# The output stage of a streaming encoder: tiles transposed before they are scaled, token sums as columns

**Trace summary.** One profiled execution on the slowest core, in us unless ns is written; L12 is line 12 of the kernel. 1 busy time (PEld: TensorE's weight loads), 2 busy tenths in 40 slices (PEclk: granted clock), 3 DMA queues, 4 the chain that ended last, 5 costly groups with the idle time before them and its releaser, 6 DMA issues. The chain is left out here.

```text
span 4048.7 us, 65942 instructions
## 1 busy us (share of the span) xinstructions
PE 3752.1 (93%) x28034; PEld 3540.9 (87%) x28034; DVE 2023.0 (50%) x2705; ACT 691.8 (17%) x1079; POOL 949.8 (23%) x777
## 2 busy tenths in 40 slices
PE   6999967887888999999999999989998999999997
PEld 5999956776557999999999999988888999999996
DVE  4543645653783553434434644337755544343346
ACT  2000124442531010000000224024420100000001
POOL 4222211110012242222322422220003322223221
PEclk8999989996988999999999999999979999999998
DMA  6455431000422111111111123232231111111111
GB/s 192 168 178 178 167 79 30 21 21 13 105 58 82 33 47 42 40 44 31 52 42 31 56 99 122 88 101 85 79 99 52 42 36 47 37 39 50 37 39 60
DMA packets 380145, 285.62 MB, mean 71 GB/s; under 512 B 18115, under 2 KB 361665, under 8 KB 373806
## 3 DMA queue, kind: packets, MB, share of 16 engines
q1 hardware_dynamic: 363856, 237.28, 19.7%
q10 hardware_dynamic: 15966, 45.51, 2.9%
q0 software_dynamic: 128, 0.00, 0.2%
HBM read 223.47 MB, written 59.29 MB: 70 GB/s over the span
## 5 line engine op out<-in xcount | busy, mean ns | idle before, releaser
L667 PE MATMUL ffn_acc<-hH,ffn_wH 128*128 128x384 f32 (+1 forms) x2112 | 716.2, 339 | 13.1 <-DVE hL L528 13.0
L667 PE MATMUL ffn_acc<-hL,ffn_wH 128*128 128x384 f32 (+1 forms) x2112 | 716.3, 339 | 0.0
L667 PE MATMUL ffn_acc<-hH,ffn_wL 128*128 128x384 f32 (+1 forms) x2112 | 493.1, 339 | 0.0
L635 POOL CAST ffn_wH<-raw 128x1024 fp32r<-128x1024 f32 (+2 forms) x164 | 142.2, 867 | 1171.0 <-PE ffn_acc L667 1171.0
L667 PEld LDWEIGHTS ffn_acc<-hH,ffn_wH 128*128 128x128 f32 x2112 | 397.7, 188 | 14.9 <-issue 13.6
L667 PEld LDWEIGHTS ffn_acc<-hL,ffn_wH 128*128 128x128 f32 x2112 | 398.3, 189 | 0.7
L667 PEld LDWEIGHTS ffn_acc<-hH,ffn_wL 128*128 128x128 f32 x2112 | 382.6, 189 | 0.0
L667 PE MATMUL ffn_acc<-ffn_uH,ffn_wH 128*128 128x384 f32 x1056 | 358.7, 340 | 7.6 <-POOL ffn_wL L637 7.6
L667 PE MATMUL ffn_acc<-ffn_uL,ffn_wH 128*128 128x384 f32 x1056 | 357.5, 339 | 0.0
L637 POOL TENSOR_TENSOR ffn_wL<-raw,ffn_wH 128x1024 fp32r<-128x1024 f32 (+2 forms) x164 | 317.8, 1938 | 13.1
L1257 ACT ACTIVATE ffn_gated<-ffn_gated 128x1152 f32<-128x1152 f32 x44 | 51.4, 1168 | 1473.4 <-DVE ffn_gated L568 1473.4
(11 more groups left out here) (562 smaller groups left out, 6810.1 us busy)
## 6 DMA issues: line engine op xcount, KB each, us to landing
in_ab_ada<-in_ada_w SPq DMA_DIRECT2D x40, 1024.0 KB, 5.0
raw<-in_w_gate SPq DMA_DIRECT2D x44, 512.0 KB, 3.8
raw<-in_w_up SPq DMA_DIRECT2D x44, 512.0 KB
pT<-in_ab_out ACTq DMA_DIRECT2D x34, 576.0 KB, 3.4
pT<-in_c_out ACTq DMA_DIRECT2D x32, 576.0 KB, 3.7
raw<-in_w_in_ab SPq DMA_DIRECT2D x34, 512.0 KB, 5.0
raw<-in_w_in_c SPq DMA_DIRECT2D x32, 512.0 KB, 4.1
hgrn_kqg<-pT SPq DMA_DIRECT2D x9, 1536.0 KB, 8.0
```

The lines of the kernel that those rows point to most:

```text
L635: nc.gpsimd.tensor_copy(wH, raw).then_inc(self.hi_half[u], 1)
L667: ins = self.nc.tensor.matmul(self.acc[0:rows, u, c, 0:n], w[:, u, k, 0:rows], x[:, k, c * CH:c * CH + n], start=(k == 0 and w is self.wH ...
```

**Old kernel.**

| what | value |
|---|---|
| median of 3 runs | 4046.96 us (4045.11 to 4047.59) |
| profiled execution, its own time | 4050.37 us |
| its span | 4048.7 us |
| TensorE granted clock, whole span | 0.954 |
| granted clock from 4006.0 to 4011.5 us | 0.87 |
| from 4011.5 to 4019.4 us | 0.50 |
| from 4019.4 to 4028.6 us (16 transposes, PE busy 3.59 us) | 0.58 |
| from 4028.6 to 4045.2 us | 0.79 |
| nine stores of 512 KB | first issued at 4028.61 us, median 2.6 us to landing, 390 to 410 GB/s in the fullest slices |
| VectorE, three operands over 128x1024, the line that forms the low parts of h (L528, 32 times) | mean 2.014 us |
| ScalarE copy over 128x8 (L925, 14 times) | mean 0.204 us |

**Computes.**

```python
def rms_norm(x, w, eps=1e-6):
    x32 = x.astype(jnp.float32)
    y = x32 * lax.rsqrt(jnp.mean(x32 * x32, axis=-1, keepdims=True) + eps)
    return (y * w.astype(jnp.float32)).astype(x.dtype)
...
        x = x + g_f * ((jax.nn.silu(h @ w_gate[layer]) * (h @ w_up[layer])) @ w_down[layer])
    y = rms_norm(x, norm_out_w)
```

**Patch.** The output phase transposes `xT` itself into three PSUM buffers of two banks. One VectorE operation per tile multiplies the transposed tile by the token's factor (a scalar of each partition) and by the weight row, which a DMA has spread over all partitions, and writes one of four row buffers. The token sums are made as columns, by 18 matmuls with one moving column each. The square of the last feature tile moves from VectorE in the feed-forward phase to ScalarE in the output phase, and its sum is formed by accumulation in PSUM. One table set is loaded by hand. The feed-forward phase no longer squares the last tile (`whole_sums` is gone).

```diff
-        if last and (self.whole_sums or turn != KD - 1):
+        if last and turn != KD - 1:
...
-        h = ph.sb("h", [P, KD, T])
-        rows = ph.sb("rows", [P, 2, D])
-        ss = ph.ps("ss", [P, 4, BANK])
-        pt = ph.ps("pt", [P, 2, 2, BANK])
...
+        RING, BANKS = 4, 3
+        rows = ph.sb("rows", [P, RING, D])
+        w_row = ph.sb("w_row", [P, D])
+        sq = ph.sb("sq", [P, T])
+        rstd = ph.sb("rstd", [P, NT])
+        ss = ph.ps("ss", [P, BANK])
+        pt = ph.ps("pt", [P, BANKS, 2, BANK])
...
         @block.scalar
         def _(act):
-            rstd_steps(nc, g, None, ss, rstd_sems)(act)
-            for t in range(NT):
-                act.wait_ge(turned, t + 1)
-                if t >= 2:
-                    act.wait_ge(outs[t % 2], 16 * (t // 2))
-                nc.scalar.copy(rows[:, t % 2, 0:512], pt[:, t % 2, 0, :]).then_inc(copied_a, 1)
+            nc.scalar.preload_act_table_set("natural_log_exp_and_others")
+            nc.scalar.activation(sq[:, :], g.xT[:, KD - 1, :], ACT.Square).then_inc(sq_done, 1)
+            act.wait_ge(summed, 1)
+            nc.scalar.activation(rstd[:, :], ss[:, 0:NT], ACT.Ln, bias=g.eps[:, 0:1], scale=1.0 / D).then_inc(ln_done, 1)
+            act.wait_ge(ln_done, 1)
+            nc.scalar.activation(rstd[:, :], rstd[:, :], ACT.Exp, scale=-0.5).then_inc(rstd_done, 1)
 
         @block.tensor
         def _(pe):
...
+            def turn(t):
+                if t >= BANKS:
+                    pe.wait_ge(scaled, t - BANKS + 1)
+                for k in range(KD):
+                    ins = nc.tensor.transpose(pt[:, t % BANKS, k // 4, (k % 4) * P:(k % 4 + 1) * P], g.xT[:, k, tile(t)],
+                                              g.ident[:, :])
+                ins.then_inc(turned, 1)
+            turn(0)
+            pe.wait_ge(sq_done, 1)
             for t in range(NT):
...
+                nc.tensor.matmul(ss[:, t:t + 1], g.sumsq[:, tile(t)], g.ones[:, 0:1], start=True, stop=False)
+                ins = nc.tensor.matmul(ss[:, t:t + 1], sq[:, tile(t)], g.ones[:, 0:1], start=False, stop=True)
+            ins.then_inc(summed, 1)
+            for t in range(1, NT):
+                turn(t)
 
         @block.vector
         def _(dve):
...
+            dve.wait_ge(w_in, 16)
+            dve.wait_ge(rstd_done, 1)
+            for t in range(NT):
+                dve.wait_ge(turned, t + 1)
+                if t >= RING:
+                    dve.wait_ge(outs[t % RING], 16 * (t // RING))
+                nc.vector.scalar_tensor_tensor(rows[:, t % RING, :], pt[:, t % BANKS, :, :].rearrange("p a c -> p (a c)"),
+                                               rstd[:, t:t + 1], w_row[:, :], ALU.mult, ALU.mult).then_inc(scaled, 1)
 
         @block.sync
         def _(sp):
+            sp.dma_start(w_row[:, :], weight.rearrange("(o n) -> o n", o=1).to_broadcast([P, D])).then_inc(w_in, 16)
             for t in range(NT):
...
+                sp.wait_ge(scaled, t + 1)
+                sp.dma_start(yp[t] if t < NTP else ys, rows[:, t % RING, :]).then_inc(outs[t % RING], 16)
```

More of the change, by code:

```diff
@@ L432, in take_mod @@
             scale_of(self.nc, self.g, layer, part // 2)
[L435 to L451, removed]
 class Norm:
@@ L1050, with __init__ @@
 class GatedAdd:
-    def __init__(self, nc, g, ph, ring, gate, sq, whole_sums=False):
+    def __init__(self, nc, g, ph, ring, gate, sq):
         self.nc, self.g, self.ring, self.gate, self.sq = nc, g, ring, gate, sq
-        self.whole_sums = whole_sums
         self.tmp = ph.sb("tmp", [P, 2, NS * LS])
@@ L1183, in ffn @@
         uH, uL = ph.sb("uH", [P, kt, T], F32R), ph.sb("uL", [P, kt, T], F32R)
-        add = GatedAdd(nc, g, ph, ring, g.modcol(layer, 5), up_[:, :], whole_sums=layer == DEPTH - 1)
+        add = GatedAdd(nc, g, ph, ring, g.modcol(layer, 5), up_[:, :])
         silu_done, shifted, multiplied, rounded, hidden = ph.sems("silu_done shifted multiplied rounded hidden")
@@ L1298, in _, with write_y @@
                     steps(dve, down + 1, half - 1, add_tiles)
-def write_y(nc, g, y_prompt, y_sample):
+def write_y(nc, g, weight, y_prompt, y_sample):
     with Phase(nc, "out") as ph:
-        h = ph.sb("h", [P, KD, T])
-        rows = ph.sb("rows", [P, 2, D])
-        ss = ph.ps("ss", [P, 4, BANK])
-        pt = ph.ps("pt", [P, 2, 2, BANK])
-        rstd_sems = ph.sems("summed ln_done rstd_done")
-        scaled, turned, copied_a, copied_v, out0, out1 = ph.sems("scaled turned copied_a copied_v out0 out1")
-        outs = (out0, out1)
+        RING, BANKS = 4, 3
[5 more added lines that the diff above has]
+        pt = ph.ps("pt", [P, BANKS, 2, BANK])
+        w_in, sq_done, summed, ln_done, rstd_done, turned, scaled = ph.sems(
+            "w_in sq_done summed ln_done rstd_done turned scaled")
+        outs = ph.sems("out0 out1 out2 out3")
         block = ph.block()
@@ L1313, in write_y @@
         ys = y_sample.rearrange("b s d -> (b s) d")
+        tile = lambda t: slice(t * P, (t + 1) * P)
         @block.scalar
         def _(act):
-            rstd_steps(nc, g, None, ss, rstd_sems)(act)
-            for t in range(NT):
-                act.wait_ge(turned, t + 1)
-                if t >= 2:
-                    act.wait_ge(outs[t % 2], 16 * (t // 2))
-                nc.scalar.copy(rows[:, t % 2, 0:512], pt[:, t % 2, 0, :]).then_inc(copied_a, 1)
+            nc.scalar.preload_act_table_set("natural_log_exp_and_others")
[4 more added lines that the diff above has]
+            nc.scalar.activation(rstd[:, :], rstd[:, :], ACT.Exp, scale=-0.5).then_inc(rstd_done, 1)
@@ L1324, in _ @@
         @block.tensor
         def _(pe):
-            rstd_steps(nc, g, True, ss, rstd_sems)
-            for t in range(NT):
[L1328 to L1336, removed]
+            def turn(t):
[5 more added lines that the diff above has]
+                ins.then_inc(turned, 1)
@@ L1360, in _ @@
             for t in range(NT):
[L1361 to L1365, removed]
+                sp.wait_ge(scaled, t + 1)
+                sp.dma_start(yp[t] if t < NTP else ys, rows[:, t % RING, :]).then_inc(outs[t % RING], 16)
+            for u in range(RING):
+                sp.wait_ge(outs[u], 16 * ((NT + RING - 1 - u) // RING))
@@ L3381, in build @@
         ffn(nc, g, A, 1)
-        write_y(nc, g, y_prompt, y_sample)
+        write_y(nc, g, A["norm_out_w"], y_prompt, y_sample)
 @contextmanager
```

**Forecast.** The prediction took the last 41 us as one chain without overlap; begin, square, sums, Ln/Exp, nine scalings and tail bring the span's end from 4048.7 to 4032.1, 16.6 less: 4030.4 us, range 4026.5 to 4034.5.

**Effect.** New time over old: 0.9971, so close to no change.

| | before | after |
|---|---|---|
| median of 9 runs | 4046.59 us (4041.74 to 4051.45) | 4036.2 us (4027.1 to 4038.27) |
| ratio, 95% interval | | 0.9971 [0.9961, 0.9981] |
| profiled execution, its own time / span | 4050.37 / 4048.7 us | 4035.27 / 4033.4 us |
| granted clock, whole span | 0.954 | 0.954 |
| output stage in the trace | 42.71 us | 29.52 us |

The kernel became faster, by 10.4 us (0.3%) between the medians; the interval, times 4046.59, is 7.7 to 15.8 us. The forecast of 4030.4, with a range of 4026.5 to 4034.5, went too low.

A forecast was written before the change was run, and what follows sets the result against it.

The forecast's parts named there:

- the pass and the buffers: Output stage: before, VectorE's scaling took 8.49 us on 16 operations before the first row left; four row buffers remove store waits.
- square of the last tile done on ScalarE: Start of the output stage: table load 1.28 us and square over 128x1152 1.17 us, ending at 4011.25.
- first scaling starts: After the sums: Ln and Exp on 128x9, no table load between, need some 0.5 us, to 4016.5.
- the price of the sums: Token sums in the output stage: 18 one-column matmuls, 3.4 us at full clock, 6.9 at half, taken as 4.8, to 4016.0.
- six matmuls of 384 columns: Token sums before the change, as the forecast counted them; they become 18 matmuls of one column.
- Moving the square: Join before the output stage: square and add, 1.36 us each, leave VectorE; stage begins about 2.8 us sooner, near 4008.75.
- The pace of the tiles: Output stage: nine VectorE scalings at 1.3 us, 11.7 in all; transposes hide at 1.0 per tile, stores take 1.31 each.
- the tail: After the last scaling, near 4028.3: 3.5 us as before plus 0.3 for queueing stores, so the span ends at 4032.1.
- branch for a low clock: Output stage: if only the TensorE clock stays low, transposes take 1.8 us per tile and pace the stage: about 4034.
- 2.1 more in the sums: Low-clock cost of the sums in the no-gain case; with scalings at 18.1 instead of 11.7 us it leaves 4039.

**Why the prediction was too low by 6 us.**

The change shortened the output stage, the last piece of the program, in which nothing overlaps with other work. Counted from the first gated add of the last tile to the end, the stage went from 42.71 to 29.52 us. That is the main cause of the measured gain of 10.4 us: the stores start 7.6 us earlier, and they follow each other without waiting for row buffers, nine issued in 10.9 us instead of 17.0. The earlier start is a balance. A tile no longer waits for a scaling pass of 16 operations and for copies (7.9 us), Ln and Exp work on nine columns with no table load between them (3.0), and the phase begins sooner (2.8); against this stand a table load and a square on ScalarE (2.5) and longer sums (3.7). The forecast named the pass and the buffers. Its terms against the trace, each counted from that gated add:

| step | forecast | measured |
|---|---|---|
| the output phase begins | 2.76 | 2.75 |
| square of the last tile done on ScalarE | 5.26 | 5.21 |
| token sums done | 10.0 | 13.10 |
| first scaling starts | 10.5 | 13.75 |
| last of nine scalings ends | 22.3 | 25.60 |
| end of the span | 26.1 | 29.52 |

**The step that failed is the price of the sums.** The forecast put 18 matmuls of one column at 4.8 us, a middle between 3.4 at full clock and 6.9 at half; they took 7.84, more than either. Its price came from a row of 64 matmuls of 16 columns in the kernel before, read as 0.19 us each at full clock. Two lines of the timeline behind that row and two windows of the same trace (columns as in the last fence of this part):

```profile
2994.51 1.86 PE L3250 MATMUL hgrn_bank<-act,hgrn_late 128*128 128x16 f32 x16
...
3002.68 3.43 PE L3250 MATMUL hgrn_bank<-act,hgrn_late 128*128 128x16 f32 x16
```

```profile
2994.00:2996.00 2.00, 1.82 (x17) 1.82 (x17) 0.13 (x1) 0.00 (x0) 0.00 (x0) 1.00 0.04 8
...
3005.00:3009.00 4.00, 4.00 (x21) 4.00 (x20) 1.55 (x7) 0.00 (x0) 0.00 (x0) 0.50 0.85 257
```

The row was misread twice. Its 64 entries are 32 float32 matmuls, each recorded twice, and only the first 16 entries ran at a clock of 1.00, the other 48 at 0.50. Rightly read, a matmul cost 0.23 us at 1.00 (1.86 for eight) and 0.43 at 0.50 (3.43 for eight), which makes 18 of them 4.2 or 7.7 us. (The "six matmuls of 384 columns" that the forecast compares with are three, by the same miscount.) The second error was to take a middle: the trace of before already showed a granted clock of 0.50 from 4011.5 to 4019.4, after TensorE had idled at the same join. The first tile's transposes, 1.06 us of work ahead of the sums, did not hold the clock: it fell at about 4008.8, some 5 us after the last dense matmul. So all 18 ran at 0.50, at 0.43 us each. With extra transposes ahead of the sums they began at full clock with 0.22 us each, took 4.89 us in all as the clock fell on the way, and the whole stage lost 2.2 us.

The Trainium skill, "TensorE: Matmul & The Clock Gate", section "LDWEIGHTS (loading the stationary operand)", says that loading the stationary operand takes a time set by its columns, P / 1.2 ns, whatever the rows. This bears on sums taken as columns, since every one-column matmul loads 128 columns. By that figure 36 recorded loads take 3.8 us (an estimate). The trace agrees at full clock (0.22 us for a float32 matmul that is recorded twice, or 0.11 us from one recorded load to the next); at half clock the measured 0.43 is about double, and the measurement decides.

**Moving the square was taken for a gain and was a small loss.** The phase did begin 2.8 us earlier, as forecast, but the sums then waited for a table load and a square on ScalarE (2.5 us) and became 18 matmuls instead of nine. The forecast had both in its sum, but did not weigh them against the 2.8 us. With the square and the add put back on VectorE the stage took 27.15 us, 2.4 less than with the whole change, and the kernel 4032.28 us.

**The pace of the tiles was right.** Nine scalings took 11.85 us (forecast 11.7), the stores no longer hold VectorE, and the tail took 3.92 (3.8). That the buffers carry this is shown: with two the stage took 36.81 us (one slow store makes 2.0 of it), and with one 50.77 us, 4.02 us a tile, and the kernel 4057.0 us. The old structure with four buffers, on the other hand, gained 2.4 us in its stage and nothing that its times can show (ratio 0.9994 [0.9985, 1.0004]): there the scaling of the last 384 tokens and transposes at a low clock (0.57) hold the tiles back. So both parts count: the new structure took 36.81 us against 42.71 with two buffers in each, and 29.52 against 40.27 with four. Transposes did not hide wholly; at half clock a tile's eight take 1.75 us, and VectorE waited 0.84 us for them in all.

**The forecast's branch for a low clock, about 4034, comes close by luck.** The sums put 3.0 us on the forecast and small terms 0.4, which makes 4033.8, inside the range. But the branch had slow transposes pace all the tiles. In the trace the clock was back soon after 4022, with six of the nine scalings still to come, and a tile took 1.32 us. Nor do the branch's own terms give 4034: nine tiles at 1.8 us instead of 1.3 are 4.5 more, and with its 2.1 more in the sums that is 4037.

**The rest, 2.4 us, is most likely scatter, which the range left too little room for.** The first three times of before lay within 2.5 us; all 9 spanned 9.7, and 9 of the changed kernel 11.2. The traces place much of it in the RWKV stage, an earlier mixer whose code the change does not touch: from its first to its last TensorE instruction it took between 370.5 and 379.8 us in the eight profiles. The longest is that of before, the shortest that of the change with two row buffers, and the clock near the end of this mixer was granted differently in them. One window of each, before first (columns: the stretch, its length, busy us and count of five engines, granted clock, DMA share, GB/s):

```profile
940.00:963.00 23.00, 18.25 (x272) 14.68 (x272) 6.78 (x15) 3.13 (x6) 0.00 (x0) 0.53 0.01 1
```

```profile
940.00:963.00 23.00, 16.66 (x303) 14.13 (x301) 7.92 (x16) 3.72 (x7) 0.00 (x0) 0.71 0.01 1
```

In the first line the clock is 0.53 of full speed, in the second 0.71. A second series of the same two kernels gave a difference of 12.2 us, nearer to the 13.2 of the stage. Whether a us or two is really lost ahead of the stage stays open; the profiles show no such loss (the stage began at 4003.88 and 4003.71 in the two of the changed kernel, at 4005.99 in that of before).

**What to carry to other kernels.**

A stage behind a barrier starts with whatever clock TensorE is granted there: price its first matmuls at the level that the trace shows at that place, not between the levels. Before a row is used as a price, look up the clock it was taken at and how many records one instruction leaves: here the row gave 0.19 us where a matmul cost 0.43. Before an operation is moved to an idle engine, ask what then waits for it: here the move brought the phase forward by 2.8 us and put 2.5 us of ScalarE and nine more matmuls into the same chain. A deeper ring pays only where the buffer is the wait that ends last: four buffers instead of two were worth 7.3 us in the new structure's profile (5.3 without one slow store) and 2.4 in the old one's.

**What the runs showed of the hardware beyond what was expected.**

- A float32 matmul with 128 stationary columns and one moving column took 0.43 us at a granted clock of 0.50 and 0.22 us at 1.00. With 16 moving columns, in the kernel before, it was 0.43 and 0.23: between one column and 16 the price hardly changed. Three matmuls of 384 columns (4.18 us at 0.50) were cheaper than 18 of one (7.84).
- After 2.8 us of idling, eight transposes (1.06 us) did not keep the clock; it fell 5 us after the last dense matmul. With 16 and 11 more transposes it fell 3 us into the one-column matmuls, at about 4007.5, though TensorE was busy for 2.96 of the 3.00 us before. Among the matmuls of 16 columns in the kernel before, the clock likewise fell from 1.00 to 0.50 between 2996 and 2998 and was 0.50 from 3005 to 3009, with TensorE busy for all of these 4.00 us. Why it falls there is open.
- In the trace with two row buffers four stores stand in the chain of waits: one took 4.71 us to land, the others 2.66 to 2.73.
